# Expert weights read in 16 KB lines, a reordered end of an item, and `w_up` issued by GpSimd, in a decoder layer with a mixture of experts

## What was changed

Four things are done together.

1. Gate and up rows are taken as `d = 16 p + 8 c + m`: chunk c of partition p is eight neighbouring rows, one line of 16 KB. Down is taken as `f = 4 p + k`; chunk c holds rows k = 2c and 2c + 1 of all 2048 columns, again one line of 16 KB per partition.
2. The activations follow. `x_t` keeps the natural order and takes the sum of L1254 directly; GpSimd writes the tile `h2` from it, in the order (m, p), and TensorE's first gather waits for all eight copies (`acc_ok`). The router reads natural order: its weights and a second row of norm weights are loaded as 128-row blocks. Gate and up are evicted from PSUM with a stride of four floats, so that the sums come out in the order of `w_down`'s rows.
3. The end of an item. The gather follows the two transposes of L1824 and stands ahead of the up product. The Sigmoid table is loaded at the start of an item, by a one-column activation. `down(0)` waits for both down chunks, and both are given back after `down(3)`. The final squares go by column block, each as soon as the additions of that block are counted in `sc_free`.
4. The two up chunks are issued by GpSimd in its own queue, with semaphores `up_full` of their own; SP issues the other four. GpSimd fills them for expert 0 after its eight copies, loads `final_norm_w` when the table is there, waits for it, and then goes through the items with the same waits as SP.

```diff
             def expert_chunks(e):
                 for name in ("expert_w_gate", "expert_w_up"):
-                    w = a[name][0, e].rearrange("e (n p j) f -> p (e n) (j f)", n=4, j=4)
+                    w = a[name][0, e].rearrange("e (p c m) f -> p (e c) (m f)", c=2, m=CH)
                     for c in range(2):
-                        yield w[:, 2 * c:2 * c + 2, :], "k"
-                w = a["expert_w_down"][0, e].rearrange("e (k p) n -> p (e k) n", k=FK)
+                        yield w[:, c:c + 1, :], "g"
+                w = a["expert_w_down"][0, e].rearrange("e (p k) n -> p (e k) n", k=FK)
                 for c in range(2):
-                    yield w[:, :, c * W:(c + 1) * W], "d"
+                    yield w[:, 2 * c:2 * c + 2, :], "k"
...
                         for c, (src, kind) in enumerate(expert_chunks(bass.ds(e, 1))):
-                            sp.wait_ge(S["item_chunk"], i * 6 + c - 5)
-                            fill(c, src, kind)
+                            if c not in (2, 3):
+                                sp.wait_ge(S["item_chunk"], i * 6 + c - 5)
+                                fill(c, src, kind)
...
             with act.Fori(0, n_items) as i:
+                act.activation(ang[:, 16:17], ident[:, 0:1], ACT.Sigmoid)
                 act.wait_ge(S["gate_ps"], i + 1)
-                act.activation(gu[:, 0], pb[2][:], ACT.Copy).then_inc(S["gate_sb"], 1)
+                act.activation(gu[:, 0].rearrange("p (k j) -> p k j", k=FK), pb[2][:].rearrange("p (j k) -> p k j", k=FK), ACT.Copy).then_inc(S["gate_sb"], 1)
...
-            act.wait_ge(S["moe_ok"], 1)
-            for t in range(TT):
-                act.activation(h2[:, t, :], x_t[:, t, :], ACT.Square, accum_out=ss[:, t:t + 1]).then_inc(S["fss_done"], 1)
+            for n in range(4):
+                act.wait_ge(S["sc_free"], n_items * 8 + 2 * n + 1)
+                for t in range(TT):
+                    cols = slice(n * BLK, (n + 1) * BLK)
+                    act.activation(h2[:, t, cols], x_t[:, t, cols], ACT.Square, accum_out=sq8[:, t, n:n + 1]).then_inc(S["fss_done"], 1)
...
+            def fill_up(c, e):
+
+                w = a["expert_w_up"][0, e].rearrange("e (p c m) f -> p (e c) (m f)", c=2, m=CH)
+                pool.dma_start(slot(EXP_SLOT[2 + c]).rearrange("p (k n) -> p k n", k=1), w[:, c:c + 1, :]).then_inc(up_full[c], 16)
+
+            wait_halves(pool, 2 * (N_DENSE - 1))
+            fill_up(0, bass.ds(0, 1))
+            wait_halves(pool, N_HALF - 2)
+            fill_up(1, bass.ds(0, 1))
             pool.wait_ge(S["tab_ok"], 1)
             pool.dma_start(bcw[:], a["final_norm_w"].partition_broadcast(P)).then_inc(S["fw_in"], 16)
             pool.wait_ge(S["fw_in"], 16)
+            n_items = pool.value_load(tab_n[:, 0:1], min_val=1, max_val=MAXI)
+            with pool.If(n_items > 1):
+                with pool.Fori(1, n_items) as i:
+                    new = pool.value_load(tab_new[:, bass.ds(i, 1)], min_val=0, max_val=1)
+                    with pool.If(new > 0):
+                        e = pool.value_load(tab_e[:, bass.ds(i, 1)], min_val=0, max_val=NE - 1)
+                        for c in range(2):
+                            pool.wait_ge(S["item_chunk"], i * 6 + c - 3)
+                            fill_up(c, bass.ds(e, 1))
...
-                    v.tensor_tensor(h2p[:, t, n].rearrange("p j d -> p d j"), x_t[:, t, cols].rearrange("p (d j) -> p d j", j=4),
-                                    pb[2 * (n % 2) + t][:].rearrange("p (d j) -> p d j", j=4), ALU.add).then_inc(S["out_free"], 1)
+                    v.tensor_tensor(x_t[:, t, cols], x_t[:, t, cols], pb[2 * (n % 2) + t][:], ALU.add).then_inc(S["out_free"], 1)
...
             pe.wait_ge(S["sel_ok"], 1)
+            pe.wait_ge(S["acc_ok"], 8)
             gather()
...
-                pe.wait_ge(S["sel_ok"], i + 2)
-                gather()
+                        pe.wait_ge(S["sel_ok"], i + 2)
+                        gather()
...
                 def down(n):
-                    if n % 2 == 0:
-                        s_ = EXP_SLOT[4 + n // 2]
-                        pe.wait_ge(full[s_], loads * 16 + 16 * FILLS[s_])
+                    if n == 0:
+                        for s_ in (EXP_SLOT[4], EXP_SLOT[5]):
+                            pe.wait_ge(full[s_], loads * 16 + 16 * FILLS[s_])
                     if n >= 2:
                         pe.wait_ge(S["dn_lo"], i * 4 + n - 1)
-                    wv = slot(EXP_SLOT[4 + n // 2]).rearrange("p (k n) -> p k n", k=FK)
                     for k in range(FK):
+                        wv = slot(EXP_SLOT[4 + k // 2])[:, (k % 2) * D:(k % 2 + 1) * D]
                         ins = pe.matmul(pb[5 + n % 2][32 * k:32 * k + 32, :], aTe[:, k, :],
-                                        wv[:, k, (n % 2) * BLK:(n % 2 + 1) * BLK], start=True, stop=True)
+                                        wv[:, n * BLK:(n + 1) * BLK], start=True, stop=True)
                     ins.then_inc(S["dn_ps"], 1)
-                    if n % 2:
+                    if n == 3:
                         pe.wait_ge(S["dn_ps"], i * 4 + n + 1)
-                        pe.sem_inc(S["item_chunk"], 1)
+                        pe.sem_inc(S["item_chunk"], 2)
```

More of the change, by code:

```diff
@@ L163, in hybrid_block @@
         a8 = pv(128)
-        w1c, w2c = pv(16), pv(16)
+        w12, w2c = pv(32), pv(16)
+        w1c, w2r = w12[:, 0:KT], w12[:, KT:2 * KT]
         ss = pv(8)
         lamv = pv(8)
-        assert o[0] <= 1056
+        assert o[0] <= 1072
         p32 = ypk[0:32, 1408:1792]
@@ L246, in hybrid_block @@
         h2p = h_t.rearrange("p t (n j d) -> p t n j d", n=4, j=4)
+        h2m = [h_t.rearrange("p t (m q) -> p t m q", m=KT)[:, :, :, 32 * n:32 * n + 32] for n in range(4)]
         h2T = [(sml, ypk)[n // 2][:, (n % 2) * W:(n % 2 + 1) * W].rearrange("p (k t) -> p k t", k=4) for n in range(4)]
@@ L295, in hybrid_block @@
         x_in = [sem(f"x_half{i}_in") for i in range(2)]
+        up_full = [sem(f"up{i}_full") for i in range(2)]
         block = ctx.enter_context(nc.Block())
@@ L308, in hybrid_block @@
         A_JOBS = 7
+        SC0 = 6
         N_UT, N_A = 2 + 4, 2 + 4 + 7 * NQ
@@ L369, in _ @@
         def _(sp):
-            sp.dma_start(ang[0:KT, 0:P], a["norm1_w"][0].rearrange("(k p) -> k p", k=KT)).then_inc(S["w1_in"], 16)
+            for n in range(2):
+                sp.dma_start(ang[n * KT:(n + 1) * KT, 0:P], a[f"norm{n + 1}_w"][0].rearrange("(k p) -> k p", k=KT)).then_inc(S["w1_in"], 16)
             for h in range(2):
@@ L384, in _ @@
                 if p == RAW + 9:
-                    for n in range(4):
-                        for name, dst in (("group", rwv[:, 4 * n:4 * n + 4, 0:NG]), ("expert", rwv[:, 4 * n:4 * n + 4, NG:NG + NE])):
-                            sp.dma_start(dst, a[f"router_{name}_w"][0, n * BLK:(n + 1) * BLK].rearrange("(p j) e -> p j e", j=4)
-                                         ).then_inc(S["rw_in"], 16)
+                    for name, dst in (("group", rwv[:, :, 0:NG]), ("expert", rwv[:, :, NG:NG + NE])):
+                        sp.dma_start(dst, a[f"router_{name}_w"][0].rearrange("(k p) e -> p k e", k=KT)).then_inc(S["rw_in"], 16)
                 if p == 4 * PPC + RAW - 1:
@@ L728, in _ @@
                         act.wait_ge(S["ss2_done"], m - 3)
-                    act.activation(bcw[:, m % 4 * BLK:(m % 4 + 1) * BLK], h2[:, t, n * BLK:(n + 1) * BLK], ACT.Square,
+                    act.activation(bcw[:, m % 4 * BLK:(m % 4 + 1) * BLK], x_t[:, t, n * BLK:(n + 1) * BLK], ACT.Square,
                                    accum_out=sq8[:, t, n:n + 1]).then_inc(S["ss2_done"], 1)
@@ L812, in _ @@
                     pool.wait_ge(S["out_free"], 21 + 2 * n + t)
-                    pool.tensor_copy(x_t[:, t, n * BLK:(n + 1) * BLK].rearrange("p (d j) -> p j d", j=4), h2p[:, t, n]).then_inc(S["acc_ok"], 1)
+                    pool.tensor_copy(h2m[n][:, t], x_t[:, t, n * BLK:(n + 1) * BLK].rearrange("p (q m) -> p m q", m=KT)).then_inc(S["acc_ok"], 1)
+            def fill_up(c, e):
[5 more added lines that the diff above has]
+            fill_up(1, bass.ds(0, 1))
             pool.wait_ge(S["tab_ok"], 1)
@@ L1437, in _ @@
                 accumulate(3)
-            v.wait_ge(S["sc_free"], n_items * 8 + 1)
-            v.sem_inc(S["moe_ok"], 1)
-            v.wait_ge(S["fss_done"], 2)
+            v.wait_ge(S["sc_free"], n_items * 8 + 1 + SC0)
+            v.wait_ge(S["fss_done"], 8)
+            steps(v.tensor_reduce(ss[:, 0:2], sq8, AX.X, ALU.add))
             steps(v.tensor_scalar(ss[:, 2:4], ss[:, 0:2], 1.0 / D, NORM_EPS, ALU.mult, ALU.add))
             v.sem_inc(S["froot_done"], 1)
-            v.wait_ge(S["fss_done"], 3)
+            v.wait_ge(S["fss_done"], 9)
             steps(v.reciprocal(ss[:, 6:8], ss[:, 4:6]))
@@ L1810, in _ @@
                         s_ = EXP_SLOT[2 * part + c]
-                        pe.wait_ge(full[s_], loads * 16 + 16 * FILLS[s_])
+                        if part == 0:
```

(3 more changed lines are left out.)

32 lines of the change are left out of this document (16 added, 16 removed).

## The program it belongs to

```
h = rms_norm(x, norm1_w);  z = h @ w_in
merged = sigmoid(gs) * (s5_branch(z) @ w_proj_ssm) + sigmoid(ga) * (diff_attention(z) @ w_proj_attn)
x = x + merged @ w_out
h2 = rms_norm(x, norm2_w)
x = x + hierarchical_moe(h2, ...)          # top-1 of 4 groups, top-2 of its 8 experts
return rms_norm(x, final_norm_w)
```

```
a = silu(xb @ w_gate[e]) * (xb @ w_up[e])      # 2048 -> 512, twice
y = a @ w_down[e]                              # 512 -> 2048, weighted and added to the token
```

## Where the time went without the edit

| | us |
|---|---|
| median of 3 runs | 1692.6 (1690.71 to 1694.11) |
| profiled execution, its own time | 1691.4 |
| its span, first to last instruction | 1689.7 |
| TensorE busy in the span | 1388.2 (82%) |
| VectorE busy | 911.2 (54%) |
| ScalarE busy | 559.4 (33%) |
| GpSimd busy | 43.4 (3%) |
| SP's queue (q1), packets' share of 16 DMA engines | 80.2% |

### Its profile

The page is one execution under the profiler, slowest core; times in us unless marked ns, Lnnn a source line. Parts: engine busy times, 40 slices in busy tenths (PEclk is TensorE's granted clock), DMA queues, the critical chain, the costliest instruction groups (busy, mean ns, idle before and its releaser), DMA issues.

```text
span 1689.7 us, 23428 instructions
## 1 busy us (share of the span) xinstructions
PE 1388.2 (82%) x8519; PEld 783.8 (46%) x8520; DVE 911.2 (54%) x1782; ACT 559.4 (33%) x788; POOL 43.4 (3%) x62
## 2 busy tenths in 40 slices
PE   6999999999989999787767777677778777677674
PEld 5788887777877888422222222222222222222221
DVE  3799787377656654444443534435354435345353
ACT  5554454456544333122222212122222222122222
POOL 5000000000000001000000000000000000000000
PEclk9999999999999999799998989989999989989997
DMA  8743665645554655699999999999969999999995
GB/s 235 164 150 100 191 195 169 189 149 151 173 200 155 244 199 207 246 420 416 418 418 416 419 416 419 418 417 419 416 265 418 419 416 419 417 418 419 416 419 216
DMA packets 143325, 522.61 MB, mean 309 GB/s; under 512 B 20256, under 2 KB 24672, under 8 KB 110128
## 3 DMA queue, kind: packets, MB, share of 16 engines
q1 hardware_dynamic: 141200, 519.11, 80.2%
q0 software_dynamic: 1264, 1.83, 0.4%
q10 hardware_dynamic: 816, 1.06, 0.2%
HBM read 515.41 MB, written 2.10 MB: 306 GB/s over the span
## 4 chain that ended last, share of the span: by engine, by line
PE 45%; DMA 42%; DVE 5%; ACT 4%; issue 2%; SPq 1%; DVEq 0%; POOL 0%; ACTq 0%
DMA r<-in_expert_w_up 40%; PE pb L1520 17%; PE pb L1667 11%; PE pb L1816 7%; PE pb L1850 2%; DMA ring<-in_expert_w_up 2%; PE pb L1783 1%; PE pb L1864 1%; DVE ring_r L857 1%; PE pb L1555 1%; PE pb L1564 1%; SPq L453 1%; ACT ring_r L497 1%; ACT r L629 1%; PE pb L1865 1%
## 5 line engine op out<-in xcount | busy, mean ns | idle before, releaser
L1520 PE MATMUL pb<-ring_r,ht_r 128*128 128x512 f32 x1024 | 327.6, 401 | 5.8 <-DVE ring_r L857 4.5
L1520 PEld LDWEIGHTS pb<-ring_r,ht_r 128*128 128x128 f32 x1024 | 192.1, 192 | 48.7 <-issue 7.7
L857 DVE TENSOR_TENSOR ring_r<-ring,ring_r 128x1024 fp32r<-128x1024 f32 x128 | 155.4, 1223 | 62.9 <-ACT ring_r L497 59.4
L497 ACT ACTIVATE ring_r<-ring 128x1024 fp32r<-128x1024 f32 x128 | 134.6, 1058 | 162.9 <-PE pb L1520 137.3
L1428 DVE TENSOR_TENSOR xa<-xa,pb 128x512 f32<-128x512 f32 x264 | 169.1, 681 | 9.5 <-PE pb L1865 9.1
L1864 PE MATMUL pb<-z_r,ht_r 128*128 128x512 f32 x264 | 125.1, 474 | 43.8 <-PE pb L1850 20.9
L754 ACT ACTIVATE z_r<-pb 128x512 fp32r<-128x512 f32 x132 | 78.8, 597 | 244.3 <-PE pb L1850 244.3
L1421 DVE TENSOR_TENSOR ypk_r<-pb,z_r 128x512 fp32r<-128x512 f32 x132 | 91.3, 692 | 123.6 <-ACT z_r L754 123.6
L1816 PE MATMUL pb<-r,ht 128*32 128x512 f32 x528 | 89.3, 809 | 72.9 <-DMA r<-in_expert_w_up 72.9
L1816 PE MATMUL pb<-ring,ht 128*32 128x512 f32 x1056 | 127.6, 600 | 8.1 <-DMA ring<-in_expert_w_up 8.1
L1864 PEld LDWEIGHTS pb<-z_r,ht_r 128*128 128x128 f32 x264 | 51.7, 196 | 175.6 <-DVE xa L1428 109.7
(11 more groups left out here) (346 smaller groups left out, 1836.6 us busy)
## 6 DMA issues: line engine op xcount, KB each, us to landing
ring<-in_w_in SPq DMA_DIRECT2D x128, 512.0 KB, 3.7
s<-in_expert_w_gate SPq DMA_DIRECT2D x32, 2048.0 KB, 21.5
ring<-in_expert_w_gate SPq DMA_DIRECT2D x32, 2048.0 KB, 23.3
ring<-in_expert_w_up SPq DMA_DIRECT2D x32, 2048.0 KB, 25.9
r<-in_expert_w_up SPq DMA_DIRECT2D x32, 2048.0 KB, 26.7
r<-in_expert_w_down SPq DMA_DIRECT2D x32, 2048.0 KB, 22.8
ring<-in_expert_w_down SPq DMA_DIRECT2D x32, 2048.0 KB, 22.5
ring<-in_w_out SPq DMA_DIRECT2D x8, 2048.0 KB, 7.9
```

The lines of the kernel that those rows point to most:

```text
L497: act.activation(ring_r[:, hi_piece(p)], ring[:, raw_piece(p)], ACT.Copy).then_inc(S["whi_ok"], 1)
L857: v.tensor_tensor(ring_r[:, raw_piece(p)], ring[:, raw_piece(p)], ring_r[:, hi_piece(p)].bitcast(F32), ALU.subtract).then_inc(S["wlo_ok"], 1)
L1520: ins = pe.matmul(pb[b0 + t][:], x_, w_[:, kk, :], start=(kt == 0 and j == 0), stop=(kt == KT - 1 and j == 2))
```

## Timing with the edit

The edit saved 1.2% of the run time.

The changed kernel takes 1672.51 us (median of 4 runs, 1671.37 to 1673.06) against 1691.65 us before in the same series. The ratio is 0.9882, 95% interval 0.9871 to 0.9894. The profiled execution took 1673.1 us (span 1671.5), 18.3 us less than that of before.

The account below looks back on a forecast made before the run. The prediction took DMA transfer of 31 experts to bound the loop. Its terms, −23.2 + 5 + 2 − 2.0 − 0.8 = −19.0 us, gave 1673 us, with an 8-in-10 range of 1660 to 1700.

Parts of the forecast that it names:

- B: Loop, where the DMA runs dry: two queues and landing order cost +5 us, late refill of down slots +2 us.
- C: Outside the loop: final squares −2.0 us, addition at the end of `w_out` −0.8 us.
- A: Loads of 31 experts in the loop: 16 KB lines halve the packets, 428 GB/s, −23.2 us.
- the estimate of −16 us that hung on 425: Expert loads at the skill's 425 GB/s: an estimated 29.6 us an expert, gain 16 us instead of 23.
- Rival 3: All 31 experts' transfers: alternating between two rings costs each packet; at the 4 KB rate +23, 1714 us; chance 0.22.
- rival 2: Expert loads: alternating rings hide the cost of a packet's start altogether; −33, 1658 us; chance 0.08.
- +5 for the order of two rings: Item without a load and last item: wait moves to the gate chunks, leaving 2.5 us uncovered each; +5 us.
- +2 for the late refill: Mainly the first item: both down slots' refill waits for 734.62, leaving 2 us idle; +2 us in all.
- 0.6 us from the reorder: End of a warm item: early gather and Sigmoid table load bring `down(0)` 0.6 us earlier, hidden mid-loop.
- Final squares: After the last addition: three of four column blocks squared inside the tail, about 2.0 us remain; −2.0 us.
- The −0.8 at the end of `w_out`: Before the loop: DVE addition loses its stride, 1098 ns against 681; only the last pair counts; −0.8 us.

Follow-up runs that it names:

- one-ring kernel: Changed kernel, but SyncE issues all six chunks of an expert in one queue and GpSimd's fills are gone; 1671.1 us (0.9876), again 1670.1 us (0.9871).

## Review

### Why the prediction came out, and which of its steps failed

The forecast was 1673 us, the median is 1672.5. In the profiled executions −19.0 was forecast and −18.3 measured. That the sum is so close is partly luck: B was forecast at +7, and the loop shows +5.0 beyond the lines (5.5 and −0.5); C was forecast at −2.8, and −0.2 came. The two misses nearly cancel. In the second execution of the changed kernel the dry time is only 0.8 us above that of before.

**A, the lines (−23.2).** Right in mechanism and size. 428 to 429 GB/s, 29.4 us an expert by this rate, −23.1 in the balance; the two kernels with shorter lines came within 2 us of their forecasts. The Trainium skill ("DMA: Bandwidth & Descriptors", Measured) has 425 GB/s for a load of 16 MB issued from GpSimd. This trace has 428 over hundreds of microseconds, and the measurement decides; the estimate of −16 us that hung on 425 was too small.

**Rival 3 and rival 2, the rings' own cost.** Both fell with the one-ring kernel: 428 GB/s with one ring and with two. That agrees with the Trainium skill ("DMA: Bandwidth & Descriptors", Issuing engines are not separate DMA queues), by which queues of different engines run on the same DMA engines and only save issue time. A loss by slower engines, as quoted beside rival 3, would have shown as a lower rate with GpSimd's ring than without; none is seen in the mean of the 16 engines, and no row splits by engine.

**B, the dry places (+5 for the order of two rings, +2 for the late refill).** The sum came near, +5.5 in the first execution (4.2 at the item without loads and 1.3 at the end) and +0.8 in the second; the reasons did not hold. The +2 for the late refill in the first item did not come (1.5 us missing there, 1.9 before). The step that failed says that the wait at the gate chunk, made by the second ring, leaves 2.5 us uncovered at each dry place, and that nothing else changes there but 0.6 us from the reorder. The runs show three terms, two of them larger:

- The merged down chunks cost some 7 us, 7 to 9 by the traces. The prediction saw that both are needed at `down(0)`, but priced only the later refill of the slot. It held the two chunks against the chain from the gate chunk, and not against the kernel as it was, where the last chunk to land is needed 4 us later, at `down(2)` (1665.72 and 1669.38 in the last item).
- The new middle gives back 3 to 5 us by estimate, where 0.6 us an item had been worked out. A part of it is likely the clock: in the last item before, the gather stood behind the wait at the second up chunk and took 2.86 us for 1.92. In the one-ring kernel with down by columns it stands ahead of that wait and takes 1.92. In the changed kernel it stands behind the wait at the gate chunk (2.56 us at 1210.49), so there this part does not hold.
- The second ring costs 5 to 7 us on the old kernel and nothing that can be told on the new one. My reading is that there the wait stands at `w_down` with one ring already. TensorE did wait at the second gate chunk 25 times, as forecast, but the wait is shared with `w_down`: 75.0 and 33.4 us, 74.7 and 33.4 in the second execution. Which of the two waits falls just ahead of the item without loads changes between executions.

**C, outside the loop.** Final squares: the direction was right, the size was not, 0.8 us instead of 2.0. ScalarE and VectorE after the last addition of the changed kernel:

```profile
1655.84 1.28 ACT L761 ACT_TABLE_LOAD   x1
...
1657.24 0.62 ACT L766 ACTIVATE z<-xa 128x512 f32<-128x512 f32 x1
...
1657.97 1.29 DVE L1453 TENSOR_TENSOR xa<-xa,pb 128x512 f32<-128x512 f32 x2 [0.23 <-PE pb L1893]
...
1661.53 0.61 ACT L766 ACTIVATE z<-xa 128x512 f32<-128x512 f32 x1
...
1662.53 0.17 DVE L1466 TENSOR_SCALAR par<-par 128x2 f32<-128x2 f32 x1
```

The prediction let three of four column blocks be squared inside the tail. But ScalarE has its last eviction and a table load (1.28 us) to do before, begins the first square at 1657.24, and the eight squares of 0.61 us each follow one another to 1662.14, though the last addition ends at 1659.26. From the last addition to the line at 1662.53 it is 3.3 us, a reduction of the eight sums included, against 4.0 before. The −0.8 at the end of `w_out`: the addition did shrink to 0.69 us, but the first refill stands at 713.93 against 713.29, and over the other kernels, with the same dense part or the old one, it stands between 712.0 and 715.8. The dense part moves by more than the term, so the term stays open.

### What to carry to other kernels

When a loop is bound by transfers with a full queue, first read what one packet costs from stretches with different line lengths, and lengthen the lines: here the rates of 4 and 8 KB lines gave 9.4 ns a packet and forecast the gain of 16 KB lines to a microsecond. Then ask which chunk lands last and when it is first needed. Merging chunks to lengthen lines also moves that need forward and the refill back, and at each place where the queue runs dry the chain behind that need is bare. Moving some of the transfers to another engine's queue changed their order here, and not their rate as long as both queues were full. It cost 5 to 7 us on the kernel whose order had been fitted to one queue, and nothing that could be told on the one that already waited for its last chunk.

### What was not expected of the hardware

The dry time of one kernel differed by 5 us between two executions (33.4 and 28.7), and with it the loop (945.3 and 940.7 us), with the same steady rate. A wait of 3.66 us brought the next product to 3.64 us, one of 1.22 us left it at 1.92: in this pair a difference of some 2 us in where a wait falls was paid once more in the speed of what followed. With down alone in GpSimd's ring the steady rate fell from 428 to 425 GB/s, in short dips around the issue of the down chunks.
